# Router of a mixture of experts: weights held, tokens streamed, route steps on both token tiles at once

## The edit

The router's weights are split into an upper and a lower part once, at the end of the first layer's mixer (one ACT copy, one DVE subtraction). The router's products hold a weight slice (128x8) stationary and stream all 256 tokens, three products for each of 8 slices of the width. The result, 8 experts by 256 tokens, is copied to SBUF, turned back by two transposes into 128 tokens by 8 experts for each tile, and copied again. On DVE the gap, the index cast and other steps take both token tiles in one instruction, or stand side by side with one wait; the membership comes ahead of the softmax weights; the subtractions that make `l_lo`, which stood ahead of the logits, stand behind the membership.

```diff
--- before.py
+++ after.py
@@ -275,6 +275,8 @@
         small = sb("small", 272)
         idx8 = sb("expert_idx", T * 8, U32)
         routw = sb("router_w", KD * EXPERTS)
+        rout_hi = sb("router_w_hi", KD * EXPERTS, F32R)
+        rout_lo = sb("router_w_lo", KD * EXPERTS, F32R)
         crowded = sb("crowded", 1, U32)
         pack = sb("pack", 2560)
         pack_at = nc.sbuf_base - 4 * 2560
@@ -401,6 +403,7 @@
         rsum = small[:, 80:112].rearrange("p (t h) -> p t h", t=T)
         rinv = small[:, 112:144].rearrange("p (t h) -> p t h", t=T)
         logit = small[:, 144:160].rearrange("p (t e) -> p t e", t=T)
+        logit_T = hbuf[0:EXPERTS, 0:S]
         top8 = small[:, 160:176].rearrange("p (t e) -> p t e", t=T)
         gap = small[:, 176:178]
         e2 = small[:, 178:180]
@@ -467,6 +470,8 @@
         moe_cleared = sem("moe_sum_cleared")
         moe_src_hi = sem("moe_src_hi_ready")
         moe_src_lo = sem("moe_src_lo_ready")
+        rout_hi_ready = sem("router_w_hi_ready")
+        rout_lo_ready = sem("router_w_lo_ready")
         max_ready = sem("max_ready")
         lin_used = sem("lin_used")
         cond_ready = sem("cond_ready")
@@ -1378,16 +1383,19 @@
                             run_all(n, i)
                 elif kind == "router":
                     pe.wait_ge(t_evac, n.tg)
-                    pe.wait_ge(s_rout, 16)
-                    rv = routw[:, :].rearrange("p (k e) -> p k e", k=KD)
-                    for t in range(T):
-                        g = n.g + t
-                        open_g(g)
-                        for k in range(KD):
-                            mm(G[:, g % 2, 0:EXPERTS], uhv[:, k, tok(t)].bitcast(F32), rv[:, k, :], k == 0, False)
-                            last = mm(G[:, g % 2, 0:EXPERTS], ulv[:, k, tok(t)].bitcast(F32), rv[:, k, :],
-                                      False, k == KD - 1)
-                        last.then_inc(g_done, 1)
+                    pe.wait_ge(rout_lo_ready, 1)
+                    open_g(n.g)
+                    for k in range(KD):
+                        cols = slice(k * EXPERTS, (k + 1) * EXPERTS)
+                        last = mm3(G[0:EXPERTS, n.g % 2, 0:S], rout_hi[:, cols], rout_lo[:, cols], uhv[:, k, :], ulv[:, k, :],
+                                   k == 0, k == KD - 1)
+                    last.then_inc(g_done, 1)
+
+                    pe.wait_ge(g_read, n.g + 1)
+                    for t in range(T):
+                        last = nc.tensor.transpose(G[:, (n.g + 1) % 2, t * EXPERTS:(t + 1) * EXPERTS], logit_T[:, tok(t)],
+                                                   ident[0:EXPERTS, 0:EXPERTS])
+                    last.then_inc(g_done, 1)
 
                     pe.wait_ge(dve_ready, n.dve + 2)
                     for t in range(T):
@@ -1819,6 +1827,9 @@
                         act.wait_ge(g_done, g + 1)
                         for h in range(HEADS):
                             sum_squares(g, t, h, DV, hbuf[:, t * VW + h * DV:t * VW + (h + 1) * DV], h == HEADS - 1)
+                    if arg == 0:
+                        act.wait_ge(s_rout, 16)
+                        nc.scalar.activation(rout_hi[:, :], routw[:, :], ACT.Copy).then_inc(rout_hi_ready, 1)
                 elif kind == "ffn":
                     run_dense(n)
                 elif kind == "moe":
@@ -2442,6 +2453,10 @@
                         last.then_inc(g_read, 1)
                         dve.wait_ge(g_read, g + 1)
                         V.tensor_tensor(y, y, proj[:, t, C_H:C_H + VW], ALU.mult).then_inc(src_ready, 1)
+                    if arg == 0:
+                        dve.wait_ge(rout_hi_ready, 1)
+                        V.tensor_tensor(rout_lo[:, :], routw[:, :], rout_hi[:, :].bitcast(F32), ALU.subtract) \
+                            .then_inc(rout_lo_ready, 1)
                 elif kind == "ln" and woven(index):
                     woven_norm(index, arg, n, before)
                 elif kind == "ln":
@@ -2480,28 +2495,36 @@
                             lower_half(kind, n, i, groups)
                         early_rest(index, 1)
                 elif kind == "router":
-                    for t in range(T):
+                    def source_low(t):
                         dve.wait_ge(moe_src_hi, t + 1)
-                        V.tensor_tensor(l_lo[t][:, :], src[:, t, :], l_hi[t][:, :].bitcast(F32), ALU.subtract)                             .then_inc(moe_src_lo, 1)
-                    for t in range(T):
-                        copy_out(n.g + t, logit[:, t, :], EXPERTS)
+                        V.tensor_tensor(l_lo[t][:, :], src[:, t, :], l_hi[t][:, :].bitcast(F32), ALU.subtract) \
+                            .then_inc(moe_src_lo, 1)
+
+                    dve.wait_ge(g_done, n.g + 1)
+                    V.tensor_copy(logit_T, G[0:EXPERTS, n.g % 2, 0:S]).then_inc(g_read, 1)
+                    dve.wait_ge(g_done, n.g + 2)
+                    V.tensor_copy(small[:, 144:160], G[:, (n.g + 1) % 2, 0:T * EXPERTS]).then_inc(g_read, 1)
                     dve.wait_ge(g_read, n.g + 2)
-                    for t in range(T):
-                        link(V.max(top8[:, t, :], logit[:, t, :]))
-                        link(V.max_index(idx8[:, t * 8:(t + 1) * 8], top8[:, t, :], logit[:, t, :]))
-                        link(V.tensor_copy(idxf[:, t, :], idx8[:, t * 8:(t + 1) * 8]))
-                        last = V.tensor_tensor(gap[:, t:t + 1], top8[:, t, 1:2], top8[:, t, 0:1], ALU.subtract)
+                    V.max(top8[:, 0, :], logit[:, 0, :])
+                    link(V.max(top8[:, 1, :], logit[:, 1, :]))
+                    V.tensor_tensor(gap, top8[:, :, 1], top8[:, :, 0], ALU.subtract).then_inc(dve_ready, 1)
+                    V.max_index(idx8[:, 0:8], top8[:, 0, :], logit[:, 0, :])
+                    link(V.max_index(idx8[:, 8:16], top8[:, 1, :], logit[:, 1, :]))
+                    link(V.tensor_copy(small[:, 184:200], idx8[:, :]))
+                    for t in range(T):
+                        last = V.tensor_scalar(rtmp[:, t, :], C("experts"), idxf[:, t, 1:2], None, ALU.is_equal)
+                    link(last)
+                    for t in range(T):
+                        last = V.scalar_tensor_tensor(out=member[:, t, :], in0=C("experts"), scalar=idxf[:, t, 0:1],
+                                                      in1=rtmp[:, t, :], op0=ALU.is_equal, op1=ALU.add)
                     last.then_inc(dve_ready, 1)
+                    source_low(0)
                     dve.wait_ge(act_ready, n.act + 1)
-
                     link(V.tensor_scalar(w1, e2, 1.0, None, ALU.add))
                     link(V.reciprocal(w1, w1))
                     link(V.tensor_tensor(w2, e2, w1, ALU.mult))
-                    for t in range(T):
-                        link(V.tensor_scalar(rtmp[:, t, :], C("experts"), idxf[:, t, 1:2], None, ALU.is_equal))
-                        link(V.scalar_tensor_tensor(out=member[:, t, :], in0=C("experts"), scalar=idxf[:, t, 0:1],
-                                                    in1=rtmp[:, t, :], op0=ALU.is_equal, op1=ALU.add))
-                    V.tensor_copy(nmax[0:1, 0:1], w1[0:1, 0:1]).then_inc(dve_ready, 1)
+                    source_low(1)
+                    dve.wait_ge(dve_ready, n.dve + 2)
                     for t in range(T):
                         link(V.tensor_scalar(rtmp[:, t, :], C("experts"), idxf[:, t, 0:1], w1[:, t:t + 1],
                                              ALU.is_equal, ALU.mult))
```

More of the change, by code:

```diff
@@ L2482, in _ @@
                 elif kind == "router":
+                    def source_low(t):
+                        dve.wait_ge(moe_src_hi, t + 1)
+                        V.tensor_tensor(l_lo[t][:, :], src[:, t, :], l_hi[t][:, :].bitcast(F32), ALU.subtract) \
[4 more added lines that the diff above has]
+                    V.tensor_copy(small[:, 144:160], G[:, (n.g + 1) % 2, 0:T * EXPERTS]).then_inc(g_read, 1)
@@ new lines, in _ @@
+                    dve.wait_ge(g_read, n.g + 2)
+                    V.max(top8[:, 0, :], logit[:, 0, :])
[4 more added lines that the diff above has]
+                    link(V.tensor_copy(small[:, 184:200], idx8[:, :]))
@@ L2483, in _ @@
                     for t in range(T):
-                        dve.wait_ge(moe_src_hi, t + 1)
-                        V.tensor_tensor(l_lo[t][:, :], src[:, t, :], l_hi[t][:, :].bitcast(F32), ALU.subtract)                             .then_inc(moe_src_lo, 1)
+                        last = V.tensor_scalar(rtmp[:, t, :], C("experts"), idxf[:, t, 1:2], None, ALU.is_equal)
+                    link(last)
                     for t in range(T):
-                        copy_out(n.g + t, logit[:, t, :], EXPERTS)
@@ L2488, in _ @@
-                    dve.wait_ge(g_read, n.g + 2)
-                    for t in range(T):
-                        link(V.max(top8[:, t, :], logit[:, t, :]))
-                        link(V.max_index(idx8[:, t * 8:(t + 1) * 8], top8[:, t, :], logit[:, t, :]))
```

(4 more changed lines are left out.)

## The computation

```python
def _moe_swiglu(u, w_router, w_gate, w_up, w_down):
    ...
    xt = u.reshape(n_tok, dm)                              # 256 x 1024
    logits = jnp.dot(xt, w_router).astype(jnp.float32)     # w_router: 1024 x 8
    top_logits, top_idx = lax.top_k(logits, TOP_K)         # TOP_K = 2
    top_w = jax.nn.softmax(top_logits, axis=-1).astype(u.dtype)
    flat_e = top_idx.reshape(-1)
    order = jnp.argsort(flat_e)
    tok = order // TOP_K
    group_sizes = jnp.bincount(flat_e, length=N_EXPERTS).astype(jnp.int32)
    xs = xt[tok]
    h = jax.nn.silu(lax.ragged_dot(xs, w_gate, group_sizes)) * lax.ragged_dot(xs, w_up, group_sizes)
    ys = lax.ragged_dot(h, w_down, group_sizes) * top_w.reshape(-1)[order][:, None]
    out = jax.ops.segment_sum(ys, tok, num_segments=n_tok)
    return out.reshape(bsz, seq, dm)
```

## Where the time went without the edit

| what | value |
|---|---|
| measured, median of 3 | 2864.49 us (2861.68 to 2866.18) |
| profiled execution, its own time | 2867.43 us |
| span of the profile | 2865.6 us |
| busy PE, DVE, ACT | 89%, 60%, 45% of the span |
| mean granted TensorE clock | 0.93 of full speed |
| granted clock, 660 to 700 us | 0.50 |
| granted clock, 710 to 740 us | 1.00 |
| busy share of the DMA engines, 684 to 700 us | 0.00 |
| first product of the router, `crowded` | 680.78 us, 701.59 us |

### Its profile

How to read it: one execution, slowest core, us unless ns; L and a number is a source line. 1 busy time by engine, 2 the same in 40 slices (tenths; PEclk the granted TensorE clock), 3 DMA queues, 4 the chain that set the end, 5 groups by cost and what they waited for, 6 DMA issues and landing times.

```text
span 2865.6 us, 33024 instructions
## 1 busy us (share of the span) xinstructions
PE 2545.3 (89%) x11708; PEld 2023.4 (71%) x11708; DVE 1714.7 (60%) x1957; ACT 1301.7 (45%) x1633; POOL 68.2 (2%) x88
## 2 busy tenths in 40 slices
PE   4967997976999999999997998989986998898995
PEld 2646884545877887887885887878864886687883
DVE  2446545346988987998996455454554553455454
ACT  1223441232877776777773442444423441144441
POOL 1000001000000000000000000000000000000001
PEclk7988998976999999999998999889998999999997
DMA  7825556712998998998995553235534552316541
GB/s 301 304 82 191 180 201 243 282 61 96 381 374 291 351 379 285 351 369 302 352 344 196 176 190 118 89 132 176 176 118 146 178 184 89 135 60 220 176 161 55
DMA packets 320206, 608.73 MB, mean 212 GB/s; under 512 B 18848, under 2 KB 158144, under 8 KB 313408
## 3 DMA queue, kind: packets, MB, share of 16 engines
q1 hardware_dynamic: 312464, 583.33, 57.1%
q0 software_dynamic: 6288, 22.55, 2.3%
q10 hardware_dynamic: 1312, 1.05, 0.1%
HBM read 605.83 MB, written 1.05 MB: 212 GB/s over the span
## 4 chain that ended last, share of the span: by engine, by line
PE 83%; DVE 7%; DMA 4%; issue 3%; ACT 2%; POOL 1%; SPq 0%; DVEq 0%; ACTq 0%
PE G L713 48%; PE A L713 27%; PE TB L713 5%; PE TB L735 2%; DMA wide<-in_w_in 1%; DMA wide<-in_ada_w 1%; PE TB L985 1%; DMA wide<-in_moe_w_gate 1%; DMA small<-in_c 1%; DVE small L2307 1%; PE TB L1066 1%; DMA arena<-in_p 1%; DVE x_tok L2319 1%; DVE w_lo L2056 1%; DVE u_lo L2270 1%
## 5 line engine op out<-in xcount | busy, mean ns | idle before, releaser
L713 PE MATMUL G<-w_hi,u_hi 128*128 128x512 f32 x1584 | 635.6, 401 | 5.4 <-DVE u_lo L2270 3.8
L713 PE MATMUL G<-w_hi,u_lo 128*128 128x512 f32 x1584 | 621.3, 392 | 0.0
L713 PE MATMUL G<-w_lo,u_hi 128*128 128x512 f32 x1584 | 621.1, 392 | 0.0
L2064 DVE TENSOR_TENSOR w_lo<-wide,w_hi 128x1024 fp32r<-128x1024 f32 x352 | 418.6, 1223 | 43.3 <-ACT w_hi L1609 34.4
L1609 ACT ACTIVATE w_hi<-wide 128x1024 fp32r<-128x1024 f32 x352 | 370.7, 1061 | 115.1 <-PE A L713 49.2
L713 PEld LDWEIGHTS G<-w_hi,u_hi 128*128 128x128 f32 x1584 | 300.2, 190 | 72.9 <-issue 9.7
L713 PEld LDWEIGHTS G<-w_lo,u_hi 128*128 128x128 f32 x1584 | 300.2, 190 | 63.2 <-issue 3.3
L713 PEld LDWEIGHTS G<-w_hi,u_lo 128*128 128x128 f32 x1584 | 299.5, 189 | 64.2
L713 PE MATMUL A<-w_hi,hidden_hi 128*128 128x512 f32 x792 | 314.8, 398 | 1.1 <-DVE hidden_lo L2076 1.1
L713 PE MATMUL A<-w_hi,hidden_lo 128*128 128x512 f32 x792 | 314.1, 397 | 0.0
L713 PE MATMUL A<-w_lo,hidden_hi 128*128 128x512 f32 x792 | 313.9, 396 | 0.0
(11 more groups left out here) (259 smaller groups left out, 3172.8 us busy)
## 6 DMA issues: line engine op xcount, KB each, us to landing
down<-in_moe_w_down SPq DMA_DIRECT2D x176, 512.0 KB, 6.4
wide<-in_ffn_w_in SPq DMA_DIRECT2D x88, 1024.0 KB, 7.6
wide<-in_moe_w_gate SPq DMA_DIRECT2D x160, 512.0 KB, 7.7
wide<-in_moe_w_up SPq DMA_DIRECT2D x160, 512.0 KB, 8.0
wide<-in_ada_w SPq DMA_DIRECT2D x48, 1024.0 KB, 7.0
down<-in_ffn_w_out SPq DMA_DIRECT2D x44, 1024.0 KB, 8.5
wide<-in_w_in SPq DMA_DIRECT2D x24, 1024.0 KB, 6.8
wide<-in_fox_w_in SPq DMA_DIRECT2D x12, 1024.0 KB, 5.1
```

The costliest lines, as they stand in the source:

```text
L713: return nc.tensor.matmul(o, lhsT, rhs, start=start, stop=stop, skip_group_check=True)
L2064: V.tensor_tensor(w_lo[at % RING][:, :], raw_piece(n, at)[0], w_hi[at % RING][:, :].bitcast(F32), ALU.subtract).then_inc(lo_ready, 1)
```

## Timing with the edit

The kernel needs nearly the same time, 0.25% less.

The kernel after took 2857.15 us (median of 9 runs, 2850.06 to 2858.61), the kernel before 2862.02 us beside it (2857.45 to 2866.43). The ratio is 0.9975, with a 95% interval of 0.9966 to 0.9984. By that ratio the kernel after is 7.2 us faster, with 4.6 to 9.7 us as the interval; the two medians themselves lie 4.9 us apart. The profiled execution of after has a span of 2848.3 us; it was the fastest of the nine, and the other eight took 4.2 to 8.6 us longer.

A forecast was written before the change was run, and what follows sets the result against it. Bound: the router's serial chain between second mixer and experts. With 7.2 us gone until the logits, 1.9 us after and part given back, the flag moves 6.1 us earlier; weight split at most 0.4; net 5.8 us, 2858.2 us (2854.5 to 2861.5).

The forecast's parts named there:

- Faster by over 0.2%: Whole kernel: the outcome class of a gain beyond 5.7 us, chance 0.55; within 0.2% had 0.42, slower 0.03.
- Products and turns: Router on TensorE: 24 products 5.3 us, copy 0.4, two turns 0.6, second copy; logits at 687.6, 7.2 us gone.
- The clock: TensorE in the router: wide products may lift it from half rate, up to 1 us more, half of it counted.
- Route steps: VectorE after the logits: paired steps and three weight steps moved let rank products start about 1.9 us less after them.
- What is given back: VectorE, membership to flag: source differences 2.36 us and weight steps 0.6 us come on, 3.2 us becoming about 6.1.
- The side cost: Beside the first mixer: splitting the router's weights costs at most 0.4 us.
- the transfer: Router to expert stage: queues are idle before the experts start, so the whole stage shifts with the flag, 6.1 us earlier.
- The rival of the prediction: Router and first mixer: narrow-output products no faster, split and waits hold mixer; gain some 2 us less waits, 2865 us.

## Afterwards

### Why the prediction was right, and which of its terms were off

**The main cause.** The router runs alone at that point of the kernel, and with 41.0 us added to it the total grew by 40.9 us (36 to 46). The change cut it by 8.0 us up to the flag `crowded`, on which the expert stage starts (20.94 to 12.91 us from the router's first product). The measured gain is 7.2 us (interval 4.6 to 9.7). The cause is in TensorE's products: the last logits copy could start 13.86 us after the first product before, and the copy of the turned logits starts 4.42 us after it now. 64 products of plain fp32 at 0.213 us each became 24 split products of 256 columns at the same 0.213 us each, of which the last nine stood 0.116 us apart because the clock had risen from half to full. With these products and VectorE's old route steps the flag came 13.01 us after the first product, with the old products and the new route steps 21.55 us.

**Direction and size.** Forecast were 2858.2 us, 6.3 us below the first measurement of before, within 2854.5 to 2861.5; measured 2857.15 us. "Faster by over 0.2%" was given 0.55; the measured ratio, 0.9975, lies beyond that bound, but the interval's upper end, 0.9984, doesn't. That the two totals lie 1.1 us apart is partly luck. The forecast had the flag 6.1 us earlier, or 6.6 us with its half microsecond for the clock, and it came 8.0 us earlier in the profile; against that, the kernel before took 2862.02 us when measured beside the kernel after, 2.5 us less than the 2864.49 us from which the forecast was counted.

**Products and turns, forecast 7.2 us gone until the logits, measured 8.6 us.** The price of a product at the half clock was right: 0.22 us forecast, 0.213 us seen. Two sizes were off. The products needed 4.4 us and not 5.3 us, since the clock rose 3.0 us into them: nine products at 0.116 in place of 0.213 us are 0.9 us. The copy, the turns and the second copy took 1.0 us from the start of the first copy to the first MAX8 (the first step on the logits), where about 1.5 us was in the sum; the copy was 0.41 us as estimated, the turns 0.3 us and not 0.6 us. No row of before stood behind the last two estimates.

**The clock, given half a microsecond of expectation and 1 us at most, gave about 0.9 us in this profile and less in others.** With the products of the change and VectorE's old route steps the clock rose 4.7 us into the products, and with the source differences ahead of the logits 4.7 us too; both then needed 5.1 us to the copy where the whole change needed 4.4 us. Against the 5.3 us that the half clock alone would have taken, an estimate from these rows, that is a gain of 0.2 us. So half a microsecond was a fair mean, and the size in a given run wasn't predictable from the trace of before, where the clock rose 3.5 us after the first product of the experts' gather. With the later rise the flag would have come 7.3 us earlier and not 8.0 us, by the same estimate. The Trainium skill, in TensorE: Matmul & The Clock Gate, Part 1, says that recent activity decides whether the clock is at half or full rate, and that the point of the rise is run-variable. By that rule the gain of the clock differs from run to run; the traces agree, with 3.0 and 4.7 us. On the first point one trace differs: with the old products done four times over, TensorE is shown busy throughout for 54.8 us and the granted clock stays at 0.50, so the activity that the profile shows as busy does not decide it there.

**Which part of the edit pays was not forecast.** The prediction priced the new products by the 256-column products with which the expert stage gathers its tokens, and never said which part of the edit pays. With the weights held but unsplit, 16 matmuls of plain fp32, 32 products in the trace, take 0.43 us for each product at the half clock; all of them at that clock would be 13.7 us, the same as the 64 narrow ones. That kernel reached its first MAX8 at 10.4 us in place of 14.1 us, and the gain is the clock's, which rose 4.6 us in. With the split as well it was 5.4 us. So the turned orientation alone gives nothing at the half clock, and splitting the operands, by which a matmul of 256 columns costs 0.213 us in place of 0.85 us, gives most of the gain. The fourth case is open: no run splits the operands and keeps the old orientation. If the ratio of four held there too, the 48 split products of 8 columns would take about 5.1 us at the half clock (0.43 us a matmul divided by four), as long as the 24 wide ones, and without the 0.8 us for turning the result. That is an estimate, not a measurement; by it the wide stream would be worth only what the clock gives back, 0.2 to 0.9 us.

**Route steps, forecast 1.9 us less to the rank products, measured 1.95 us.** From the first MAX8 to the end of the membership it was 3.67 us and is 1.72 us, in the whole change and with the steps alone.

**What is given back, forecast 2.9 us, measured 2.6 us.** From the membership to the end of the flag VectorE needed 3.2 us and now needs 5.8 us (6.1 us forecast). The two source differences (the subtractions that make `l_lo`, which the change moved behind the membership) are the cause: with them put back under the products, the time from the first MAX8 to the flag fell from 7.49 to 5.22 us. The route steps of the change alone, on the old products, made the router 0.6 us longer (21.55 against 20.94 us). So that half of the change loses 0.6 us as it stands and would gain 1.7 us (6.88 to 5.22 us) with the differences left where they were. That the rank products finish under VectorE's work was right; with the differences put back they end some 0.5 us before VectorE takes the second tile's result. The prediction had both numbers, 1.9 us gained and 2.9 us given back, and did not say that their sum is a loss.

**The side cost and the transfer.** The split of the weights was allowed 0.4 us beside the first mixer. The ACT copy took 0.27 us and the DVE subtraction 0.22 us in the first mixer; the next stage's second group of turns came 0.14 us later against its first group, and by the router nothing of that was left (0.32 us ahead of before at both ends). That the whole shift reaches the end was argued from idle queues; with the old products done four times over, 41.0 us were added to the router and 40.9 us (36 to 46) to the total.

**The rival of the prediction**, narrow-output products no faster than the old ones' 0.43 us per pair, with the first mixer held up, didn't come about: a product with 8 output rows streams its 256 columns in 0.213 us, and the mixer's 0.14 us was gone by the router. With the weights held in plain fp32 the products would have been no faster than the old ones but for the clock.

### What to carry to other kernels

When a small matmul in plain fp32 stands alone on the path, split its operands: with the narrow operand held and the long one streamed, plain fp32 reached the first copy at 9.4 us and the split form at 4.4 us, where 13.9 us stood before. Turning the product costs 0.8 us for turning the result back; whether it pays once the operands are split was not measured, so try the split in the old orientation first. When the wait that hid a side task is shortened, look at whether the task still fits under it before moving it: 2.36 us of VectorE work fitted under 5.1 us of products, with 2.5 us of idle time behind it, and moving it behind them cost 2.3 us. For changes of this size compare one stretch from a fixed instruction to a fixed instruction; single spans differed by 17 us where the change was worth 8 us.

### What the runs showed of the hardware that was not expected

- TensorE kept its half clock (0.50) through 54.8 us of unbroken products with 8 moving columns, shown as 10.00 us busy in every 10 us. In the 256-column products of the router it rose to 1.00 3.0 to 4.7 us in, even where only 8 of the 128 stationary columns were used. The busy share of the profile doesn't tell whether the clock will rise.
- It can also fall while TensorE is shown busy. In the second block of the kernel before, matmuls of plain fp32 with 128x128 stationary and 16 moving columns begin at 1824.33 at full clock, 0.113 us for each product. 2.9 us later the clock drops to half, in windows that show TensorE busy throughout, and the rest take 0.213 us each (windows: length, busy, granted clock, DMA share, GB/s):

```profile
1826.00:1827.00 1.00, 1.00 (x11) 1.00 0.00 0
1827.00:1828.00 1.00, 1.00 (x8) 0.61 0.00 0
1828.00:1829.00 1.00, 1.00 (x6) 0.50 0.00 0
```

- At the half clock, a matmul of plain fp32 with 8 stationary and 256 moving columns took 0.85 us, and one with 128 stationary and 8 moving columns 0.43 us, though it streams a thirty-second of the columns. A plain fp32 matmul of 256 columns costs four split products of 256 columns (0.85 against 0.213 us).
